# Encoder layer: another order for the first two input tiles, and another point at which a weight slot is given back

**Profile.** How to read it: one execution, slowest core, us unless ns; L and a number is a source line. 1 busy time by engine, 2 the same in 40 slices (tenths; PEclk the granted TensorE clock), 3 DMA queues, 4 the chain that set the end, 5 groups by cost and what they waited for, 6 DMA issues and landing times.

```text
span 1081.0 us, 12849 instructions
## 1 busy us (share of the span) xinstructions
PE 1052.4 (97%) x4810; PEld 870.3 (81%) x4810; DVE 679.7 (63%) x797; ACT 397.1 (37%) x526; POOL 393.0 (36%) x199
## 2 busy tenths in 40 slices
PE   8899999999999999999999999999999999999996
PEld 6787887888888788878888888888888877888885
DVE  4668777304777863755887887888675333444465
ACT  3043333212334345474566466456530111111012
POOL 3412212223121223543553553554332365435123
PEclk9899999999999999999999999999999999999998
DMA  7111011231110111322211210221120333223412
GB/s 285 39 40 39 19 39 32 81 141 59 40 38 20 30 39 49 117 107 69 59 49 30 59 49 30 69 59 33 37 98 25 151 117 116 78 99 132 177 45 111
DMA packets 22668, 78.56 MB, mean 73 GB/s; under 512 B 2528, under 2 KB 2912, under 8 KB 22496
## 3 DMA queue, kind: packets, MB, share of 16 engines
q1 hardware_dynamic: 20032, 69.48, 19.7%
q10 hardware_dynamic: 2592, 8.48, 2.0%
HBM read 65.36 MB, written 12.58 MB: 72 GB/s over the span
## 4 chain that ended last, share of the span: by engine, by line
PE 85%; DVE 5%; issue 4%; DMA 3%; POOL 1%; ACT 1%; SPq 0%; DVEq 0%; ACTq 0%; POOLq 0%
PE proj L525 22%; PE proj L527 22%; PE proj L526 22%; PE aux L589 2%; DMA raw<-stream 2%; PE aux L525 2%; PE aux L526 2%; PE aux L527 2%; PE aux L571 2%; PE proj L758 1%; PE aux L758 1%; PE aux L756 1%; PE proj L756 1%; PE proj L757 1%; PE aux L757 1%
## 5 line engine op out<-in xcount | busy, mean ns | idle before, releaser
L525 PE MATMUL proj<-xt_hi,w_hi 128*128 128x512 f32 x896 | 357.4, 399 | 9.3 <-POOL w_lo L457 7.2
L527 PE MATMUL proj<-xt_hi,w_lo 128*128 128x512 f32 x896 | 350.8, 392 | 0.0
L526 PE MATMUL proj<-xt_lo,w_hi 128*128 128x512 f32 x896 | 350.6, 391 | 0.0
L454 POOL TENSOR_SCALAR w_hi<-raw 128x1024 fp32r<-128x1024 f32 (+1 forms) x74 | 93.4, 1262 | 580.4 <-PE proj L525 551.3
L457 POOL TENSOR_TENSOR w_lo<-raw,w_hi 128x1024 fp32r<-128x1024 f32 (+1 forms) x74 | 215.8, 2916 | 6.2
L525 PEld LDWEIGHTS proj<-xt_hi,w_hi 128*128 128x128 f32 x896 | 169.1, 189 | 43.0 <-issue 5.9
L527 PEld LDWEIGHTS proj<-xt_hi,w_lo 128*128 128x128 f32 x896 | 168.8, 188 | 36.6
L526 PEld LDWEIGHTS proj<-xt_lo,w_hi 128*128 128x128 f32 x896 | 169.3, 189 | 30.6
L839 ACT ACTIVATE probs<-masked,neg_max 128x385 f32<-128x385 f32 (+1 forms) x64 | 37.9, 593 | 135.9 <-DVE neg_max L1122 135.9
L1044 DVE TENSOR_TENSOR gate_r<-gate_r,racc 128x1024 f32<-128x1024 f32 x8 | 14.5, 1811 | 79.7 <-ACT gate_r L1014 79.7
L527 PE MATMUL proj<-h_hi,w_lo 128*128 128x512 f32 x160 | 62.6, 391 | 0.0
(11 more groups left out here) (140 smaller groups left out, 1712.5 us busy)
## 6 DMA issues: line engine op xcount, KB each, us to landing
raw<-stream SPq DMA_DIRECT2D x80, 512.0 KB, 3.5
spill<-part ACTq DMA_DIRECT2D x16, 512.0 KB, 2.6
attn_in<-spill SPq DMA_DIRECT2D x8, 1024.0 KB, 5.0
x_raw<-x_t SPq DMA_DIRECT2D x8, 512.0 KB, 9.6
rows<-x_rows SPq DMA_DIRECT2D x8, 512.0 KB, 7.4
out<-rows SPq DMA_DIRECT2D x7, 512.0 KB, 2.6
raw<-stream SPq DMA_DIRECT2D x10, 256.0 KB, 2.6
rotary<-tables SPq DMA_DIRECT2D x1, 1024.0 KB, 12.5
```

The lines of the kernel that those rows point to most:

```text
L454: nc.gpsimd.tensor_scalar(hi, raw[:, raw_slot, cols], 1.0, 0.0, ALU.mult, ALU.add)\
L525: begun = nc.tensor.matmul(bank, wh, mov_hi, start=first, stop=False)
L526: nc.tensor.matmul(bank, wh, mov_lo, start=False, stop=False)
L527: return begun, nc.tensor.matmul(bank, wl, mov_hi, start=False, stop=last)
```

**Starting point.**

| what | us |
|---|---|
| time, median of 3 runs (1080.85 to 1082.71) | 1081.33 |
| time of the profiled execution | 1082.75 |
| span of the profiled execution | 1081.0 |
| TensorE busy in the span (97%) | 1052.4 |
| start to start of two products of 512 columns at full clock (33 of them from 41.60 to 49.12) | 0.228 |
| end of the last low part of x on VectorE | 22.54 |
| start of the last slice of the second tile | 30.32 |

**Reference program.**

```python
proj = jnp.einsum('bsd,de->bse', x, w_in[l]) + b_in[l]      # 1024 x 1024 by 1024 x 7168, float32
q, k, v, g_attn, x_rnn, g_rnn, m_attn, m_rnn = jnp.split(proj, split_at, axis=-1)
q = _rope(q.reshape(B, S, N_Q_HEADS, HEAD_DIM), pos)
k = _rope(k.reshape(B, S, N_KV_HEADS, HEAD_DIM), pos)
attn = _window_attention(q, k, v, attn_sink[l]) * jax.nn.silu(g_attn)
...
x = _layernorm(ALPHA * x + out, ln_gain[l], ln_bias[l])
```

**Modification.** The constant `LAG` goes from 3 to 4: the two tiles take four slices in turn, then the keys' tile its last four and the values' tile its last four. The matmul of the values' tile that raises `unit_begun` for slot 0 is the first one of its slice `KT - LAG` = 4, which follows the keys' last slice directly, instead of the first one of its slice 7.

```diff
-LAG = 3
+LAG = 4
...
                     first, last = half_slice(n, k * P, buf[n], half, xt_hi[:, k, :], xt_lo[:, k, :],
                                              k == 0, k == KT - 1)
-                    if half == 0 and k == (0, KT - 1)[n]:
+                    if half == 0 and k == (0, KT - LAG)[n]:
                         first.then_inc(unit_begun, 1)
```

**Predicted.** TensorE was taken to bound the kernel, standing idle for a weight split at the change. An earlier start of 3.7 us plus 2.9 us of recovered clock made 6.6 us: 1074.8 us, range 1073.2 to 1077.8.

**Effect.** Change in run time: -0.33%.

| what | before | changed |
|---|---|---|
| time, median of 6 runs each, us | 1081.76 (1080.85 to 1082.71) | 1077.68 (1077.08 to 1080.00) |
| time of the profiled execution, us | 1082.75 | 1080.00 |
| its span, us | 1081.0 | 1078.2 |
| granted clock over the span | 0.994 | 0.995 |

The ratio is 0.9967, with a 95% interval of 0.9955 to 0.9980: faster by 0.33%, about 4 us of the 6.6 that were forecast.

A forecast was written before the change was run, and what follows sets the result against it.

The forecast's parts named there:

- Where the kernel was bound, and the earlier split: Ahead of the third tile, TensorE idles 3.54 us for GpSimd's split, which would start near 26.9 us instead of 31.00.
- The start of the third tile: On TensorE, the third input tile would start at 31.7 us instead of 35.38, 3.7 us earlier.
- The clock at the start: Behind the removed idle, 6.22 us at a granted clock of 0.54 would run at full clock, returning 2.9 us.
- Everything behind waits on TensorE in the same way and shifts with it.: After the third tile, all later work would move earlier with TensorE, keeping the sum of 6.6 us.
- The way to slower: Further on, two waits of the removed size open, each with slow clock (6.6 us): 1088 us; slower by over 0.2%: 0.01.
- a clock that dips at the start all the same: At the third tile, the clock falls even without the idle, giving 1077.6 us; no separate chance given.

**Why the prediction was right at the start and wrong behind it.**

The main cause of the measured gain: GpSimd may split the third weight unit 3.7 us earlier (27.30 against 31.00 us). TensorE's stop of 3.54 us ahead of the third tile is gone, and with it the stretch at 1.2 GHz behind it. In the two profiles that is 6.17 us at the end of the third tile, and 6.2 us still at the last scan of the recurrent stage, near 790 us. The main cause of the smaller sum: the profiled execution of the changed kernel then lost 3.4 us to slow clock behind two later stops (1.99 and 1.84 us), which the kernel before has too (1.72 and 1.95 us) and had passed at full clock. The median kept 4.1 us of the 6.6 that were forecast.

- **Where the kernel was bound, and the earlier split.** It was said that TensorE stands still for the split, that the split would start three slices earlier, near 26.9 us, and take 1.05 and 2.40 us beside VectorE's rotation of the keys. It started at 27.30 and took 1.06 and 2.41. Right.
- **The start of the third tile.** Said: 31.7 us with no idle. It was 32.06 with none; the whole start of that execution lies about 0.4 us later (the second tile's last product at 31.83 against 31.45). With the slot given back earlier and the old order of slices, 0.17 us of idle were left, and the kernel took 1076.28 us beside 1082.35; with the new order and the old give-back it took 1081.26 beside 1081.11. So the give-back did it, and the order adds next to nothing.
- **The clock at the start.** Said: without the idle it holds, which is worth 2.9 us. It held. But the size came from one execution. With the idle still there, the third tile took 13.74, 12.65 and 12.43 us in three profiles and 10.89 in the changed kernel, so the slow clock cost 1.5 to 2.9 us. Sixteen products put into the wait, with the weights as late as ever, kept the clock and gained 2.1 us (1078.97 beside 1081.11). With the two later stops taken away in both kernels the change was worth 6.3 us, which leaves about 2.6 beside the 3.7 of the start. So on the mean this term was too large by 0.3 to 0.8 us, by estimate.
- **"Everything behind waits on TensorE in the same way and shifts with it."** This step failed. The waits did shift, but the clock behind them was not the same. In the changed kernel's profile the granted clock fell to half behind both late stops, for 3.4 us each, which lost 1.7 us each, and the lead shrank from 6.2 to 2.8 us. All six executions of that series had a mean clock of 0.995 or 0.996 over the span; only the profiled one shows where it was lost. In a later series four of five had 0.997, the profile showed 1.00 behind the same stops, and the kernel took 1075.53 us beside 1080.45. With the stops taken away in both kernels by issuing two pairs of loads earlier, the change was worth 6.3 us (1077.64 to 1071.32), nearly the whole forecast sum. By estimate, of the 2.5 us that are missing on the median of the first series 0.3 to 0.8 are the size of the slow clock at the start, and the other 1.7 to 2.2 are about one late stretch of slow clock in each execution.
- **The other side.** The way to slower was named as two waits further on that open anew, each with slow clock. The waits were there already, only the slow clock was new, and in the profile it took back 3.4 us where 13.2 had been named. That the measured 1077.68 us lies beside the 1077.6 named for a clock that dips at the start all the same is chance: the clock held there and dipped near 869 and 917 us.

What stays open is why the late stops get slow clock in one execution and not in another, and why the first series has a lower clock in all its executions than four of five had in the later one. The length of the stop alone does not decide it: 1.84 us was followed by slow clock in one execution and 1.95 us was not in another. The executions also ran on several chips, which no run here separates. The Trainium skill ("TensorE: Matmul & The Clock Gate", Part 1: The HAM clock gate) says that the monitor that sets TensorE's clock runs free, without a reset when a kernel starts, and that one kernel has a different number of slow products at its start from run to run. That would fit late stretches that come and go with one program, but no run here set the monitor's phase on purpose, so it is not shown as their cause.

**What to carry to other kernels.**

Give a buffer back on the first instruction behind its last reader. Here a refill of 3.5 to 4.3 us that was let go 3.7 us late stopped TensorE for 3.5 us, and the stop was billed again as slow clock, 1.5 to 2.9 us in three profiles. When such a stop is removed, look at the stops that are left further on, even ones that cost only their length in the profile at hand: they can give part of the gain back in other executions, so price slow clock as a range over several executions and take the remaining stops out as well (here by issuing two pairs of loads earlier, worth 3.5 us in the kernel before by itself). Where a wait can't be removed, products without use can hold the clock through it (16 of them ahead of the third tile of the kernel before gained 2.1 us).

**What the runs showed of the hardware.**

The same idle of 3.3 to 3.5 us was followed by slow clock that cost 2.85, 1.76 and 1.54 us in three executions. Stops of 1.99 and 1.84 us were each followed by 3.4 us at half clock in one execution, while ten stops of 1.55 to 1.95 us in five other profiles were followed by none. TensorE's granted clock was 1.00 behind a wait of 3.8 us in which it multiplied zeros. GpSimd's second pass over a weight unit took 2.40 or 2.41 us beside a VectorE operation with one input in PSUM, and 3.19 to 3.25 us where it started behind a VectorE operation with both inputs in SBUF. Where it started 0.13 us ahead of such an operation, it took 2.34 and 2.39 us, and VectorE's subtraction took 3.29 and 3.34 us where it had taken 1.53.
